# Zeros on TensorE while x comes in, norm weights spread by TensorE, and ScalarE's order in a scan step

**Trace summary.** The page is one execution under the profiler, slowest core; times in us unless marked ns, Lnnn a source line. Parts: engine busy times, 40 slices in busy tenths (PEclk is TensorE's granted clock), DMA queues, the critical chain, the costliest instruction groups (busy, mean ns, idle before and its releaser), DMA issues.

```text
span 1503.2 us, 19957 instructions; the slowest of 8 cores (1496.9 to 1503.2 us)
## 1 busy us (share of the span) xinstructions
PE 1450.8 (97%) x6960; PEld 661.0 (44%) x6960; DVE 808.6 (54%) x992; ACT 648.5 (43%) x1071; POOL 68.3 (5%) x102
## 2 busy tenths in 40 slices
PE   5899999988999999999999999999999999999998
PEld 2344443433444444444444444444444444444443
DVE  2336723666555345545567555566555445545567
ACT  4456655766443044304455333345443044304454
POOL 1000000000100000000000100100010001000000
PEclk9999999999999999999999999999999999999999
DMA  9921110164624033213345523365334033213314
GB/s 209 231 71 22 22 43 8 36 67 61 86 42 55 1 43 50 35 22 43 49 63 92 68 33 42 57 99 86 56 57 55 2 43 50 33 24 43 49 43 182
DMA packets 120338, 89.12 MB, mean 59 GB/s; under 512 B 62495, under 2 KB 107824, under 8 KB 120240
## 3 DMA queue, kind: packets, MB, share of 16 engines
q0 software_dynamic: 54336, 49.34, 25.8%
q1 hardware_dynamic: 65904, 38.50, 10.3%
HBM read 114.09 MB, written 8.39 MB: 81 GB/s over the span
## 4 chain that ended last, share of the span: by engine, by line
PE 91%; ACT 3%; DVE 3%; issue 2%; DMA 1%; ACTq 0%; DVEq 0%; SPq 0%
PE PS L478 39%; PE PS L406 27%; PE PS L558 11%; PE PS L737 11%; ACT xtm L331 1%; PE PS L785 1%; DVE gl_s_u L835 1%; PE PS L792 1%; PE PS L827 1%; DVE PS L883 1%; DVE xtm L351 0%; PE PS L773 0%; PE PS L856 0%; DMA X<-x 0%; PE PS L373 0%
## 5 line engine op out<-in xcount | busy, mean ns | idle before, releaser
L406 PE MATMUL PS<-wring_u,ffn_h_u 128*128 128x512 bf16 x1408 | 304.9, 379 | 0.0
L478 PE MATMUL PS<-xna_u,wring_u 128*128 128x512 bf16 x1344 | 292.2, 379 | 2.6 <-DVE ffn_h_u L511 2.6
L478 PE MATMUL PS<-xnb_u,wring_u 128*128 128x512 bf16 x1344 | 292.0, 379 | 0.0
L413 DVE TENSOR_TENSOR X<-X,PS 128x512 f32<-128x512 f32 x256 | 173.7, 686 | 155.4 <-PE PS L406 155.3
L497 ACT ACTIVATE ffn_a_u<-PS,vecs_sb 128x1024 f32<-128x1024 f32 x88 | 98.0, 1114 | 274.3 <-PE PS L478 274.3
L406 PEld LDWEIGHTS PS<-wring_u,ffn_h_u 128*128 128x128 bf16 x1408 | 137.8, 98 | 166.1
L478 PEld LDWEIGHTS PS<-xna_u,wring_u 128*128 128x128 bf16 x1344 | 131.3, 98 | 161.5 <-issue 3.0
L478 PEld LDWEIGHTS PS<-xnb_u,wring_u 128*128 128x128 bf16 x1344 | 131.6, 98 | 158.5
L510 ACT ACTIVATE ffn_a_u<-ffn_a_u 128x1024 f32<-128x1024 f32 x88 | 93.0, 1057 | 229.6 <-DVE ffn_a_u L506 229.5
L511 DVE TENSOR_TENSOR ffn_h_u<-ffn_a_u,PS 128x1024 bf16<-128x1024 f32 x88 | 107.5, 1222 | 125.2 <-ACT ffn_a_u L510 117.9
L504 DVE SCALAR_TENSOR_TENSOR ffn_a_u<-ffn_g_u,vecs_sb,ffn_a_u 128x1024 f32<-128x1024 f32 x88 | 113.0, 1284 | 78.0 <-ACT ffn_g_u L503 72.8
(11 more groups left out here) (97 smaller groups left out, 1084.6 us busy)
## 6 DMA issues: line engine op xcount, KB each, us to landing
wring_u<-f_w_up POOLq DMA_DIRECT2D x14, 1024.0 KB, 13.5
wring_u<-f_w_down POOLq DMA_DIRECT2D x44, 256.0 KB, 8.9
X<-x SPq DMA_DIRECT2D x16, 512.0 KB, 9.9
out<-X SPq DMA_DIRECT2D x16, 512.0 KB, 2.6
wring_u<-f_w_up POOLq DMA_DIRECT2D x8, 768.0 KB, 12.9
wring_u<-b_w_in POOLq DMA_DIRECT2D x12, 512.0 KB, 9.9
X<-a_w_out SPq DMA_DIRECT2D x8, 512.0 KB, 14.9
gamma<-gam SPq DMA_DIRECT2D x5, 512.0 KB, 7.0
```

Source lines behind the costliest of these rows:

```text
L406: ins = nc.tensor.matmul(self.PS[:, b, :], Y[:, k, yi * 128:(yi + 1) * 128], w[k].ap[:, n * 512:(n + 1) * 512], start=(k == 0), stop=(k == ...
L413: lambda: nc.vector.tensor_tensor(xs, xs, self.PS[:, b, :], ALU.add))
L478: ins = nc.tensor.matmul(self.PS[:, bank, :], blk.ap[:, kc, q * 128:(q + 1) * 128], self.xn(kc, hh * 8 + t * 4), start=(kc == 0), stop=(kc ...
```

**Old kernel.**

- time, median of 3 runs: 1506.6 us (1505.29 to 1506.96)
- the profiled execution's own time: 1504.55 us
- its span, slowest core: 1503.2 us
- PE busy: 1450.8 us (97%)
- DVE busy: 808.6 us (54%)
- ACT busy: 648.5 us (43%)
- PE busy in 0 to 10, 10 to 20, 20 to 30 us: 0.00, 4.43, 7.75 us
- PE busy in 30 to 40, 40 to 50, 50 to 60 us: 10.00, 6.24, 8.94 us
- PE busy in 220 to 260 and 300 to 380 us: 37.05 and 65.86 us

**Task.**

```python
def _rmsnorm(x, g):
    y = x * lax.rsqrt(jnp.mean(x * x, axis=-1, keepdims=True) + 1e-6)
    return y * g

def _gla_mixer(x, w_in, w_gate_up, b_gate, gn, w_out):   # chunks of 64, 4 heads
    q, k, v, r, gl = jnp.split(x @ w_in, SPLITS_A, axis=-1)
    log_a = jax.nn.log_sigmoid(gl @ w_gate_up + b_gate) / 16
    ...
    k_dec = k * jnp.exp(tot[:, :, None] - cum)           # cum: log decay within a chunk
    upd = jnp.einsum('bnlhk,bnlhv->nbhkv', k_dec, v)
    def step(state, inp):                                # over the chunks
        q_c, d_c, u_c = inp
        state = d_c[..., None] * state + u_c
        return state, jnp.einsum('blhk,bhkv->blhv', q_c, state)
    ...
    o = rmsnorm_per_head(o) * gn * jax.nn.silu(r)
    return o @ w_out

for i in range(2):                                       # layer 0: GLA, layer 1: short convolution
    x = x + mixer_i(_rmsnorm(x, norm_i))
    x = x + _conv_ffn(_rmsnorm(x, f_norm[i]), ...)
out = _rmsnorm(x, final_norm)
```

**Change tried.** At the start: the norm's weights come as one row; PE multiplies that row by a row of ones into two PSUM banks, and DVE reads the weights there until they are copied to SBUF. PE multiplies zeros in `busy`. ACT begins with an Ln of a constant. All eight x tiles are issued in one row; the first transfer of wr waits for tile 6 instead of tile 5, the staging of w_out for wv instead of wk. Turned tiles, and q of tiles 0 to 3, are evicted by DVE. The norms of tiles 4 to 7 stand earlier. The last two folds of w_out, and the loads of x tiles 8 and 9, come after the first scan step. In a scan step the first norm stands before the second cast, a second norm after the read; the last step updates and projects before it reads.

```diff
 # norm_b
-        self.dve.op(self.bX[i] + [self.bRST[s], self.bGB[g]], ... self.GB[g][:], ALU.mult, ALU.mult))
+        gam, bgam = self.gps or (self.GB[g][:], [self.bGB[g]])
+        self.dve.op(self.bX[i] + [self.bRST[s]] + bgam, ... gam, ALU.mult, ALU.mult))
 # turn_pe
-        self.copy_on(self.evac_alt(t), self.XN[t // 8][...], pt, ...)
+        self.copy_on(self.dve, self.XN[t // 8][...], pt, ...)
 # gla_start
+        self.act.op([self.bones], [self.bRST[0]], lambda: nc.scalar.activation(
+            self.RST[:, 0:1], self.cst[:, 1:2], AF.Ln))
         self.sp.dma(self.X[:, 0, :], xv[0], [], self.bX[0])
+        self.sp.dma(self.GB[0][0:1, :], self.gam_d[0:1, :], [], [self.bGB[0]])
         self.sp.dma(self.consts[:], self.consts_d, [], [self.bconst])
-        self.sp.dma(self.X[:, 1, :], xv[1], [], self.bX[1])
-        self.load_gamma("a_norm")
-        for i in range(2, 4):
+        for i in range(1, 8):
             self.sp.dma(self.X[:, i, :], xv[i], [], self.bX[i])
+        self.sp.dma(self.vecs[:], self.vecs_d, [], [self.bvecs])
...
+        self.dve.op([], [self.bV[0]], lambda: nc.vector.memset(self.V[:, 0, 0:512], 0.0))
+        self.dve.op([], [self.bRS], lambda: nc.vector.memset(self.RS[0:1, 0, :], 1.0))
...
-        self.sp.wait(self.bX[2][0].w)
-        for i in range(4, 8):
-            self.sp.dma(self.X[:, i, :], xv[i], [], self.bX[i])
-        self.sp.dma(self.vecs[:], self.vecs_d, [], [self.bvecs])
-        self.pool.wait(self.bX[5][0].w)
+        self.pool.wait(self.bX[6][0].w)
         self.pool.dma(self.Wr[:, 0], win[:, :, 2048:2560], [], [self.bWr[0]])
...
-        self.sp.wait(self.bWk[0].w)
+        self.sp.wait(self.bWv[1].w)
...
             x_in((10, 11, 12, 13))
+
+        def last_wo():
             fold(6)
             fold(7)
             x_in((8, 9))
 # gla_first
-        st = [self.norm_tile("a_norm", i, True) for i in range(3)]
-        self.turn_pe(st[0])
-        st.append(self.norm_tile("a_norm", 3, True))
-        for i in range(1, 4):
+        self.singles = (0, 1, 2, 3, 4)
+        self.busy(12)
+        self.gps = self.PS[:, 6:8, :].rearrange("p b c -> p (b c)"), self.bPS[6:8]
+        def spread():
+            for n in range(2):
+                ins = nc.tensor.matmul(self.PS[:, 6 + n, :], self.RS[0:1, 0, :], self.GB[0][0:1, n * 512:(n + 1) * 512],
+                                       start=True, stop=True)
+            return ins
+        self.pe.op([self.bRS, self.bGB[0]], self.bPS[6:8], spread)
+        self.busy(6)
+        st = [self.norm_tile("a_norm", i, True) for i in range(2)]
+        for i, n in ((0, 1), (1, 5), (2, 8), (3, 0)):
+            if i >= 2:
+                st.append(self.norm_tile("a_norm", i, True))
             self.turn_pe(st[i])
+            self.busy(n)
+        self.singles = (0, 1, 2, 3, 4, 5)
+        st.append(self.norm_tile("a_norm", 4, True))
         self.g_gate(0)
         self.g_softplus(0)
         self.g_softplus(1)
+        self.turn_pe(st[4])
         self.g_decay(0)
-        st = [self.norm_tile("a_norm", 4, True)]
+        st.append(self.norm_tile("a_norm", 5, True))
         self.g_decay(1)
-        self.g_q(0, 0)
-        self.turn_pe(st[0])
-        st.append(self.norm_tile("a_norm", 5, True))
-        self.g_q(0, 1)
-        self.turn_pe(st[1])
         st.append(self.norm_tile("a_norm", 6, True))
-        self.g_q(0, 2)
+        self.g_q(0, 0, self.dve)
+        self.turn_pe(st[5])
         st.append(self.norm_tile("a_norm", 7, True))
-        self.g_q(0, 3)
-        self.turn_pe(st[2])
-        self.turn_pe(st[3])
+        self.g_q(0, 1, self.dve)
+        self.turn_pe(st[6])
+        self.g_q(0, 2, self.dve)
+        self.turn_pe(st[7])
+        self.dve.op(self.gps[1], [self.bGB[0]], lambda: nc.vector.tensor_copy(self.GB[0][:], self.gps[0]))
+        self.gps = None
+        self.singles = tuple(range(8))
+        self.g_q(0, 3, self.dve)
+    def busy(self, n):
+        def mm():
+            for _ in range(n):
+                ins = self.nc.tensor.matmul(self.PS[:, 5, :], self.V[:, 0, 0:128], self.V[:, 0, 0:512],
+                                            start=True, stop=True)
+            return ins
+        if n:
+            self.pe.op([self.bV[0]], [self.bPS[5]], mm)
 # gla_scan
             self.g_v(g, 1)
+            for what in norms.get(g, [])[:1]:
+                self.norm_a(*what)
             if i >= 1:
                 self.g_cast(1)
-            for what in norms.get(g, []):
-                self.norm_a(*what)
             if g == NTT - 1:
+                self.g_update(g, 0)
+                self.g_out(g - 2)
                 self.g_read(g - 1)
-                self.g_update(g, 0)
                 self.g_cast(0)
-                self.g_out(g - 2)
                 self.g_update(g, 1)
...
             if i >= 1:
                 self.g_read(g - 1)
+            for what in norms.get(g, [])[1:]:
+                self.norm_a(*what)
             if i == 2:
                 self.g_gate((g + 2) // 4)
+            if g == 0:
+                self.last_wo()
```

More of the change, by code:

```diff
@@ L350, in norm_b @@
         g = GNORM[gname] % 2
-        self.dve.op(self.bX[i] + [self.bRST[s], self.bGB[g]], [self.bXTM[s]], lambda: nc.vector.scalar_tensor_tensor(
-            self.XTM[s][:], self.X[:, i, :], self.RST[:, s:s + 1], self.GB[g][:], ALU.mult, ALU.mult))
+        gam, bgam = self.gps or (self.GB[g][:], [self.bGB[g]])
+        self.dve.op(self.bX[i] + [self.bRST[s]] + bgam, [self.bXTM[s]], lambda: nc.vector.scalar_tensor_tensor(
+            self.XTM[s][:], self.X[:, i, :], self.RST[:, s:s + 1], gam, ALU.mult, ALU.mult))
         t = i if gname != "a_norm" else 8 + i % 8
@@ L375, in turn_pe @@
         self.pe.op([self.bXTM[s], self.bones], [self.bPS[b]], tr)
-        self.copy_on(self.evac_alt(t), self.XN[t // 8][:, :, t % 8 * 128:(t % 8 + 1) * 128], pt,
+        self.copy_on(self.dve, self.XN[t // 8][:, :, t % 8 * 128:(t % 8 + 1) * 128], pt,
                      [self.bPS[b]], [self.bXN[t]])
@@ L691, in gla_start @@
         self.late_wo = late_wo
+        self.last_wo = last_wo
         self.wo = [WBlock(self.Wo[:, k, :], [self.bWo[k]], None) for k in range(KC)]
     def gla_first(self):
-        st = [self.norm_tile("a_norm", i, True) for i in range(3)]
-        self.turn_pe(st[0])
-        st.append(self.norm_tile("a_norm", 3, True))
-        for i in range(1, 4):
+        nc = self.nc
+        self.singles = (0, 1, 2, 3, 4)
+        self.busy(12)
+        self.gps = self.PS[:, 6:8, :].rearrange("p b c -> p (b c)"), self.bPS[6:8]
+        def spread():
+            ins = None
+            for n in range(2):
[8 more added lines that the diff above has]
+                st.append(self.norm_tile("a_norm", i, True))
             self.turn_pe(st[i])
+            self.busy(n)
+        self.singles = (0, 1, 2, 3, 4, 5)
+        st.append(self.norm_tile("a_norm", 4, True))
         self.g_gate(0)
@@ L703, in gla_first @@
         self.g_softplus(1)
+        self.turn_pe(st[4])
         self.g_decay(0)
-        st = [self.norm_tile("a_norm", 4, True)]
+        st.append(self.norm_tile("a_norm", 5, True))
         self.g_decay(1)
-        self.g_q(0, 0)
-        self.turn_pe(st[0])
-        st.append(self.norm_tile("a_norm", 5, True))
-        self.g_q(0, 1)
-        self.turn_pe(st[1])
         st.append(self.norm_tile("a_norm", 6, True))
-        self.g_q(0, 2)
+        self.g_q(0, 0, self.dve)
+        self.turn_pe(st[5])
         st.append(self.norm_tile("a_norm", 7, True))
-        self.g_q(0, 3)
-        self.turn_pe(st[2])
-        self.turn_pe(st[3])
+        self.g_q(0, 1, self.dve)
[3 more added lines that the diff above has]
+        self.dve.op(self.gps[1], [self.bGB[0]], lambda: nc.vector.tensor_copy(self.GB[0][:], self.gps[0]))
+        self.gps = None
+        self.singles = tuple(range(8))
+        self.g_q(0, 3, self.dve)
         for j in range(HEADS):
-            self.g_q(1, j)
+            self.g_q(1, j, self.act)
         for jh in range(2):
@@ L723, in gla_first @@
                     self.g_r(sg, j)
-        self.dve.op([], self.bS, lambda: self.nc.vector.memset(self.S[:], 0.0))
+        self.dve.op([], self.bS, lambda: nc.vector.memset(self.S[:], 0.0))
         self.late_wo()
         self.singles = (0, 1, 2, 3)
+    def busy(self, n):
+        def mm():
+            ins = None
+            for _ in range(n):
[4 more added lines that the diff above has]
+            self.pe.op([self.bV[0]], [self.bPS[5]], mm)
     def dense(self, w, bw, rhs_tile, out, n, consume):
@@ L750, in g_gate, with g_q, consume @@
                    lambda ps, bp: self.act.op([bp], [self.bGL], lambda: nc.scalar.copy(self.GL[0:16, :], ps[0:16, :])))
-    def g_q(self, sg, j):
+    def g_q(self, sg, j, eng):
         nc = self.nc
+        out = self.QT[:, sg % 2, j, :]
+        scale = float(DK) ** -0.5
+        def consume(ps, bp):
+            if eng is self.act:
```

(18 more changed lines are left out.)

**Outcome.** The kernel now needs 0.98% less time.

The changed kernel takes 1492.65 us (median; its runs lie between 1487.67 and 1493.43 us, one disturbed run left out), the kernel before 1506.75 us beside it. The ratio is 0.9902, with a 95% interval of 0.9879 to 0.9924: 14.1 us less.

The account below looks back on a forecast made before the run. PE, busy 97% of the span, was taken as the bound; 14 us at the start and 9 in the second scan, in all 23 us, less a little for new waits, gave 1486 us, between 1480 and 1494.

Parts of the forecast that it names:

- 14 us at the start: Start of the kernel: x tiles loaded, normalized and turned sooner, with PE kept awake by zeros; 14 us less.
- 9 us in the second scan: Second scan: three PE waits, for a square, for decays and for a state update, shrink by 3, 4 and 2 us.
- a little for new waits: Whole kernel: a small unsized loss to new waits, taken off the 23 us gained at the start and in the second scan.
- The norm of tile 7: At the start, on ACT: it would finish near 32 us instead of 49, by the forecast's own estimate.
- the gate projections at 44 to 48 us instead of 60.3: At the start, on PE: kept awake by zeros, it could begin the gate projections at about 44 to 48 us.
- PE's wait for a square on ACT: Second scan: PE stands 2.85 us for it; the second norm of a step following the read saves 3 us.
- its wait for ACT's decays: Second scan: PE stands 3.20 us for them; the second norm of a step following the read saves 4 us.
- the last step's wait for DVE: Second scan's last step: PE stands 2.00 us for a DVE state update; projecting before reading saves 2 us.
- The way to end slower that the forecast feared: Start and step 1: w_out's staging waits for wv, folds hold DVE, late tiles stop ACT; about 1510 us; slower 0.02.

**Why the prediction was right, and where its sum was off.**

The forecast was 1486 us, 20.6 us less than the 1506.6 us known then, from 14 us at the start and 9 us in the second scan, less a little for new waits; measured were 1492.65 us, 14.1 us less. The main cause is what was forecast, in two halves of 9.0 and 9.5 us: PE stands and crawls less while x comes in and is normalized, and ACT's order in a scan step no longer holds PE. With the scan step's old order put back alone the kernel took 1498.55 us, and the second scan's stretch went from 96.39 back to 106.07 us (105.90 in the kernel before). With the zeros left out alone it took 1496.8 us, with the evictions given back to ACT alone 1497.91 us; the gate projections then began at 55.52 and 57.28 us instead of 50.11, and at 59.08 in the kernel before. These two losses, 5.4 and 7.2 us, are more than the 9.0 us together, since with the evictions on ACT the clock is lost as well. What the weights spread by PE, the x transfers in one row and the early Ln give by themselves is not shown.

**"14 us at the start" was mis-sized: it measured 9.0 us.** The mechanism is there. The norm of tile 7, forecast to leave ACT near 32 us, began its last step there between 32.7 and 36.4 us on the eight cores, where the kernel before began it at 45.9 to 48.9. But the step from there to "the gate projections at 44 to 48 us instead of 60.3" left out four things.
- The 60.3 us that it starts from belong to the latest of the eight cores; the median core began at 59.08 us. That is 1.2 of the 5 us.
- A new wait on PE, 2.2 to 2.8 us on every core. The norm's weights lie in two PSUM banks until DVE copies them to SBUF, and the bank allocator may give those banks out one q too early. With the banks handed out later the gate projections began 3.1 us sooner, at 47.02 us.
- The zeros hold the clock up on five of the eight cores only. On core 0 the decay's 128x512 product takes 1.10 us, at the higher clock of 2.4 GHz; on core 6 it takes 2.04 us, at 1.2 GHz, after the same wait of 0.99 us. On two of the five the clock falls behind the new wait (on core 5 the 40 matmuls of q take 10.48 us, on core 0 8.79). The three cores that keep it began the gate projections at 47.55 to 47.86 us, within the forecast, the others at 50.10 to 52.13. The Trainium skill, "TensorE: Matmul & The Clock Gate", section "What's actually happening", says that the monitor behind the gate does not start afresh with a kernel and that the count of matmuls at the lower clock therefore differs from run to run. The cores here, which run one program, differ in that way; that this is the reason is not shown.
- The x tiles came hardly sooner: the gate-down projection, which needs tiles 0 to 3, starts at a median of 20.11 us instead of 21.33, although half a megabyte of broadcast weights is gone, and on the cores of the two pages at 20.18 instead of 19.61.

**What the start could still have given stands under a second limit.** With the bank wait alone removed the kernel took 1487.85 us, by the ratios 2.7 us less than the change, with intervals that overlap, and the stretch from the first scan's start to the second's grew from 147.94 to 150.11 us: ACT's norm of tile 8 then waits for that tile's transfer, with a cast behind it that PE's read needs, and PE stood 3.36 us on core 5. With that norm also put behind the read the kernel took 1484.4 us, clear of the change's time, and this stretch 146.19 us, 1.7 us less than in the changed kernel. The Trainium skill, "PSUM — Partial Sum Buffer", section "Engine vs sequencer instructions", calls the queues of ScalarE, VectorE and GpSimd strictly first in, first out; the trace agrees, with the cast at 88.10 us behind a norm that began at 86.33. A little of this was already in the change: the read of step 1 waits 1.46 us behind the norm, and the first scan's stretch is 0.5 us longer.

**The second scan's 9 us came out as 9.5, in part by luck.** The forecast gave 3 us to PE's wait for a square on ACT, 4 us to its wait for ACT's decays and 2 us to the last step's wait for DVE. On core 5 in both traces they came out as 4.0, 5.0 and -0.7, with 2.1 not forecast. Up to the decay of step 10, where the wait for the square was, the scan takes 22.66 instead of 26.69 us, and from the decay of step 14 to the last value projection, where the wait for the decays was, 10.47 instead of 15.52. In between two waits of 0.98 us each for ACT's decays went as well (no term of the sum held them): 52.19 instead of 54.32 us. The last step takes 10.20 instead of 9.50 us: this term failed. The forecast counted the step's new order as a gain of 2 us by itself, and forgot that the same change puts a norm ahead of the cast in that step: with the old order put back there alone, PE waited 3.3 to 3.5 us for that cast, and the step took a median of 12.2 us. So the new order repairs most of what the norm's new place breaks, and no more.

**The traced execution flatters the change: 18.5 us on its median core, 14.1 us in the measured time.** It is the fastest of four, with a median core of 1482.7 us. In the others the slowest core took 1490.7 to 1492.1 us with a median core of 1485.8 to 1486.3, some 15 us under the 1501.15 us of the kernel before. These three have no trace, but a core's time goes with its granted clock: 0.986 to 0.988 on their cores of 1490 us and more, 0.994 or 0.995 on those between 1480 and 1483 us. The traced execution shows waits behind which the clock falls on some cores and not on others. The wait of 1.46 us in the second scan costs core 0 another 1.4 us (3.31 us for eight matmuls) and core 5 nothing (1.89 us after the same wait); behind the start of the FFN, core 0 loses 3.4 us more than core 5 (1164.0 us to the end against 1160.7). That the other executions lost their time in the same places is not shown.

**The way to end slower that the forecast feared did not come.** It had the staging of w_out wait for wv, the folds hold DVE past 86 us and tiles 8 and 9 come late. The staging did wait (on core 0 it began at 61.5 us, before at 51.6), but wv landed 35.4 us after its issue instead of 41.5, the w_out rows took 9.1 us, and on core 0 the folds were done at 79.5 us and the first key product in the scan was multiplied on DVE at 77.49 us. Its second half, the late tile 8, is the second limit above: it is met once the start comes 3 us earlier.

**What to carry to other kernels.**

When a buffer is lent to something longer-lived than usual (here PSUM banks that hold weights), an allocator by age hands it out as the oldest: give it back only when its last reader is done, not when that reader is listed. On an engine that works in the listed order, ask of each instruction what it waits for and who stands behind it; a norm that is free in one step blocks a cast in the step where its input comes late. And size a gain from the first stage by its next limit as well: here the next stage grew by 2.2 us when the start came 3.1 us earlier, until the norm that waits for a transfer stood behind the read.

**What was not expected of the hardware.**

Multiplying zeros raises PE's clock: the first twelve zero matmuls take 5.28 us (440 ns each), six of them later 1.47 us. And one program on eight cores, with the same wait of 0.99 us before the same product, shows 1.10 us for it on core 0 and 2.04 us on core 6. PE of core 0 after, then of core 6 after, 0 to 56 us:

```profile
2.10 5.28 PE L758 MATMUL PS<-gl_v_u 128*128 128x512 bf16 x12 [2.10 <-DVE gl_v_u L635]
...
9.22 1.47 PE L758 MATMUL PS<-gl_v_u 128*128 128x512 bf16 x6
```

```profile
25.07 2.04 PE L828 MATMUL PS<-gl_sp_u,consts_sb 128*128 128x512 f32 x2 [0.99 <-ACT gl_sp_u L820]
26.90 1.71 PE L835 MATMUL PS<-consts_sb,gl_sp_u 128*128 128x2 f32 x8
```

Over 0 to 40 us the granted clock reads 1.00 on core 0 and 0.87 on core 6. It reads 1.00 over the first 8 us of core 0 as well, where the twelve zero matmuls take twice as long as later, so at the start of a trace the length of a matmul tells more. The wait is the same; what it costs is not.
